# Splitting each weight chunk into high and low parts by halves of 512 columns

### Which function is being tuned?

```python
for i in range(DEPTH):
    u = x * (1 + scale) + shift
    y = mixer_dilated(u, a_w_in[j], a_w_out[j], rel_bias)   # or mixer_mla(u, ...)
    x = layernorm(DEEPNORM_ALPHA * x + gate * y, ln_g[i], ln_b[i])
...
for i in range(DEPTH_2):
    m = _conv_mixer(hn, ...)       # or _pool_mixer, _diff_attention
    x = x + _rms(m, g[1])
    f = (jax.nn.silu(xn @ w_gate) * (xn @ w_up)) @ w_down   # xn = _rms(x, g[2])
    x = x + _rms(f, g[3])
```

### What does the change do?

The copy and the subtraction of a chunk are each issued as two instructions of 512 columns. The semaphore hi_ready rises by two for a chunk; GpSimd waits for each half of its own. lo_ready rises once for a chunk as before, with the second half, so TensorE and SyncE wait as they did.

```diff
+HALVES = (slice(0, CW // 2), slice(CW // 2, CW))
...
     def split_hi(act, c0, step=0):
...
-        nc.scalar.activation(w_hi[:, slot, :], w_raw[:, slot, :], ACT.Copy).then_inc(hi_ready, 1)
+        for half in HALVES:
+            nc.scalar.activation(w_hi[:, slot, half], w_raw[:, slot, half], ACT.Copy).then_inc(hi_ready, 1)
...
             def four(i):
                 for s in range(RING):
-                    pool.wait_ge(hi_ready, i * RING + s + 1)
-                    nc.gpsimd.tensor_tensor(w_lo[:, s, :], w_raw[:, s, :], w_hi[:, s, :].bitcast(F32),
-                                            ALU.subtract).then_inc(lo_ready, 1)
+                    for h, half in enumerate(HALVES):
+                        pool.wait_ge(hi_ready, 2 * (i * RING + s) + h + 1)
+                        ins = nc.gpsimd.tensor_tensor(w_lo[:, s, half], w_raw[:, s, half], w_hi[:, s, half].bitcast(F32),
+                                                      ALU.subtract)
+                    ins.then_inc(lo_ready, 1)
```

### What did one profiled run look like?

How to read it: one execution, slowest core, us unless ns; L and a number is a source line. 1 busy time by engine, 2 the same in 40 slices (tenths; PEclk the granted TensorE clock), 3 DMA queues, 4 the chain that set the end, 5 groups by cost and what they waited for, 6 DMA issues and landing times.

```text
span 2952.8 us, 36120 instructions
## 1 busy us (share of the span) xinstructions
PE 2824.9 (96%) x13540; PEld 2364.3 (80%) x13540; DVE 1496.5 (51%) x2015; ACT 931.7 (32%) x1291; POOL 1128.0 (38%) x461
## 2 busy tenths in 40 slices
PE   6999999999999999998999999989999989999997
PEld 5888877888787888876888878977888878788886
DVE  4544556776765644137543057647443066564412
ACT  3333424663323222234222233323222232322222
POOL 1443224102342544432444433223444434344443
PEclk9999989999899999999999999999999999999999
DMA  7564223101232333331333322212333323233332
GB/s 261 172 191 140 71 75 118 37 22 58 72 100 64 109 98 94 106 119 51 105 94 100 105 81 75 71 50 79 99 98 96 105 78 100 79 96 96 94 105 93
DMA packets 106121, 284.95 MB, mean 97 GB/s; under 512 B 38669, under 2 KB 38797, under 8 KB 104675
## 3 DMA queue, kind: packets, MB, share of 16 engines
q1 hardware_dynamic: 99360, 257.64, 29.0%
q10 hardware_dynamic: 6643, 25.64, 2.4%
HBM read 280.98 MB, written 8.85 MB: 98 GB/s over the span
## 4 chain that ended last, share of the span: by engine, by line
issue 62%; POOL 25%; PE 12%; POOLq 1%; DVE 0%; DMA 0%; ACT 0%; ACTq 0%; DVEq 0%
POOL w_lo L579 25%; PE ps L425 4%; PE ps L427 4%; PE ps L426 4%; DMA hot<-in_onehot 0%; POOLq L578 0%; POOLq L166 0%; PE ps L593 0%; DVE x L2108 0%; DVE tmp L2102 0%; PE ps L470 0%; ACT w_hi L418 0%; PE ps L465 0%; PE ps L462 0%; ACTq L1219 0%
## 5 line engine op out<-in xcount | busy, mean ns | idle before, releaser
L579 POOL TENSOR_TENSOR w_lo<-w_raw,w_hi 128x1024 fp32r<-128x1024 f32 x452 | 1127.1, 2497 | 1811.3 <-ACT w_hi L418 1811.2
L425 PE MATMUL ps<-u_hi,w_hi 128*128 128x512 f32 x2240 | 891.5, 398 | 56.6 <-DVE u_lo L1912 38.0
L426 PE MATMUL ps<-u_lo,w_hi 128*128 128x512 f32 x2240 | 882.3, 394 | 0.0
L427 PE MATMUL ps<-u_hi,w_lo 128*128 128x512 f32 x2240 | 882.0, 394 | 0.0
L418 ACT ACTIVATE w_hi<-w_raw 128x1024 fp32r<-128x1024 f32 x452 | 474.8, 1054 | 804.4 <-PE ps L427 779.0
L425 PEld LDWEIGHTS ps<-u_hi,w_hi 128*128 128x128 f32 x2240 | 427.7, 191 | 153.6 <-DVE u_lo L1912 40.2
L426 PEld LDWEIGHTS ps<-u_lo,w_hi 128*128 128x128 f32 x2240 | 427.7, 191 | 90.0 <-issue 1.9
L427 PEld LDWEIGHTS ps<-u_hi,w_lo 128*128 128x128 f32 x2240 | 426.9, 191 | 90.6
L427 PE MATMUL ps<-h_hi,w_lo 128*128 128x512 f32 x704 | 273.9, 389 | 0.0
L425 PE MATMUL ps<-h_hi,w_hi 128*128 128x512 f32 x704 | 273.9, 389 | 0.0
L426 PE MATMUL ps<-h_lo,w_hi 128*128 128x512 f32 x704 | 273.9, 389 | 0.0
(11 more groups left out here) (288 smaller groups left out, 3360.8 us busy)
## 6 DMA issues: line engine op xcount, KB each, us to landing
w_raw<-in_stream SPq DMA_DIRECT2D x452, 512.0 KB, 3.6
late_ring<-in_ada_late ACTq DMA_DIRECT2D x32, 512.0 KB, 4.7
ada_ring<-in_ada SPq DMA_DIRECT2D x8, 1024.0 KB, 8.1
dilated_bias_rows<-dilated_bias SPq DMA_DIRECT2D x18, 244.1 KB, 5.2
band_a<-dilated_bias_rows SPq DMA_DIRECT2D x96, 28.0 KB, 2.0
x<-in_x SPq DMA_DIRECT2D x8, 256.0 KB, 6.3
bias_rows<-bias_scratch ACTq DMA_DIRECT2D x4, 512.0 KB, 7.5
out_yT<-x SPq DMA_DIRECT2D x8, 256.0 KB, 2.0
```

Of the source, the lines that this page charges most:

```text
L425: nc.tensor.matmul(o, w[0], v[0], start=start, stop=False)
L426: nc.tensor.matmul(o, w[0], v[1], start=False, stop=False)
L427: return nc.tensor.matmul(o, w[1], v[0], start=False, stop=stop)
L579: nc.gpsimd.tensor_tensor(w_lo[:, s, :], w_raw[:, s, :], w_hi[:, s, :].bitcast(F32), ALU.subtract).then_inc(lo_ready, 1)
```

### What were the times without the change?

| | |
|---|---|
| Median of three runs | 2956.84 us (2954.23 to 2957.26) |
| Profiled execution | 2954.7 us, span 2952.8 us |
| Granted TensorE clock, mean | 0.971 |
| TensorE matmuls (PE) | 2824.9 us busy (96%), 13540 instructions |
| VectorE (DVE) | 1496.5 us busy (51%), 2015 |
| ScalarE (ACT) | 931.7 us busy (32%), 1291 |
| GpSimd (POOL) | 1128.0 us busy (38%), 461 |

### What happened to the run time?

About level: a run takes 0.36% less time than it did.

The change made the kernel faster: a median of 2945.05 us (2940.18 to 2952.75, 13 runs) against 2956.51 us (2951.64 to 2961.36, 13 runs), a ratio of 0.9964 with a 95% interval of 0.9954 to 0.9974. The profiled execution has a span of 2939.5 us, 13.3 us less than that of the kernel before.

The account below looks back on a forecast made before the run. TensorE was taken to bound the kernel. Terms: 0 for steady stages, plus up to 2 us for attention stages and boundaries, minus up to 1 us from VectorE and the start; forecast 2957.3 us, range 2952 to 2964 us.

Parts of the forecast that it names:

- That TensorE bounds the kernel, and that splitting the weights runs ahead of it: Whole kernel: TensorE busy nearly all the span; only two waits, 9.4 us together, end on a low part from GpSimd.
- The cost on ScalarE of two copies for one: Each of 452 chunks: 1.27 us for two copies against 1.05, about 95 us busy time; nothing on the steady path.
- GpSimd's halves: GpSimd's weight subtractions: 2.5 us a whole chunk, each half estimated at 1.25 to 1.45 us, with no row to show it.
- The failed step: VectorE's h_hi cast, 2.23 us, seems held by GpSimd; halves may free it sooner; with the start, minus up to 1 us.
- the sentence about the cast: On VectorE's h_hi cast: TensorE does not wait on it, so freeing it sooner brings little.
- the term: VectorE freed sooner by halved GpSimd instructions: together with the kernel's start, minus up to 1 us in the sum.
- the one row with the largest sum: The row of VectorE's h_hi cast, averaging 2.23 us, near to one GpSimd subtraction.
- The 38.0 us that TensorE waited on u_lo at boundaries: Layer boundaries: TensorE's largest group of waits, seven of them, ends on VectorE's u_lo.
- The step that was called neutral: GpSimd's first half may start about 0.4 us sooner; low part ready within some 0.4 us of before, either way.

### Why was the prediction wrong?

The main cause of the outcome: certain VectorE instructions that begin while GpSimd's subtraction runs stand still until it ends (below, they are held), and some of those stood on TensorE's path. Halving GpSimd's instruction shortens the longest hold to about half where VectorE gets its turn after one half. With the subtraction alone in halves the kernel took 2939.8 us, a ratio of 0.9937 (0.9925 to 0.9949); with ScalarE's copy alone in halves it took 2955.6 us, 1.0000 (0.9991 to 1.0008). The change measured 2945.1 us, 0.9964 (0.9954 to 0.9974).

- **That TensorE bounds the kernel, and that splitting the weights runs ahead of it.** This held. TensorE was idle for 9.4 us on a low part before and for 8.8 us after, and splitting ScalarE's copies alone moved nothing.
- **The cost on ScalarE of two copies for one, estimated at 0.21 us a chunk and 95 us in all.** The direction was right and the size too large: its busy time rose by 41.5 us (474.8 to 516.3 us), 0.09 us a chunk, as two copies in a row took 1.14 us where one took 1.05. It was predicted to be mostly off the path, which it was.
- **GpSimd's halves, estimated at 1.25 to 1.45 us.** They took 1.39 us in the mean.
- **The failed step: that halves free VectorE sooner, but that TensorE does not wait on VectorE's h_hi cast in the feed-forward parts, so that this brings little, at most 1 us.** The hold was seen, and the sentence about the cast is true: with halves only inside the feed-forward parts the mean cast fell from 2.23 to 1.22 us and the time stayed, 1.0001 (0.9992 to 1.0010). What the term should have held is 6.1 us of idle time in the profiled pair, and 11.0 us where the subtraction alone was split. The mistake was to let the one row with the largest sum stand for all held instructions. The same hold lay on the addition of x at the pooling boundary (2.43 us, then 0.93 us), on the scaling of the latent attention's probabilities (1.84 us at most, then 1.47 us) and on an m_lo, the low part of an attention head's output (2.19 us, then 0.69 us), each with TensorE waiting behind it. The 38.0 us that TensorE waited on u_lo at boundaries stood in the prediction, but not that held instructions lie on the way to u_lo. The 6.1 us of idle time that TensorE lost in the profiled pair are a sum of such small terms: 2.2 us on the probabilities, 1.4 and 1.2 us on u_lo at boundaries and 1.5 us on m_lo of the attention heads, with 1.9 us given back on m_lo of the convolutions (the next point), and tenths elsewhere. With halves only outside the feed-forward parts, where the casts stay at 2.23 us, the ratio was 0.9937 (0.9923 to 0.9950), all of the gain that halves of the subtraction alone gave.
- **The step that was called neutral: a first half that starts 0.4 us sooner.** It costs. In the latent attention the earlier start put the second subtraction just ahead of VectorE's scaling, which then waited for nearly all of it (1.47 us, against 0.73 us where GpSimd starts later). With the change's halves, but GpSimd waiting for the whole high part, the ratio was 0.9941 (0.9927 to 0.9955), near to the 0.9937 with a whole copy. ScalarE's two copies stayed in it, so their cost is not what the change lost. Against the change's 0.9964 that is 0.0023, or 6.8 us of 2956.5, each taken against the kernel before on its own chip; the two intervals just touch, but that of the whole copy with halved subtractions (up to 0.9949) lies below that of the change (from 0.9954). Of the 6.8 us the profiles show 4.6 us as idle time of TensorE (107.2 against 102.6 us). In the feed-forward parts the earlier start also moved the hold to the multiplication ahead of the cast (0.75 to 1.65 us in the mean), which TensorE did not wait for.
- **What the prediction left out: TensorE's clock.** In the profiled pair, 6.1 of 13.3 us are shorter idle time, and about 7.1 us are 14.2 us less at 1.2 GHz. Over all runs the clock's share is smaller. The span times the mean granted clock, an estimate of the span at the full clock, averages 2867.2 us before and 2860.0 us for the change, so 7.2 of the 10.8 us between the mean times are not the clock's; with the subtraction alone in halves it averages 2853.9 us, so 13.3 of 17.0 us are not. Among the change's own runs the time went from 2940.2 us at a mean granted clock of 0.974 to 2952.8 us at 0.969, so most of its scatter is the clock's.

The Trainium skill, in "SBUF — State Buffer", section "Who interferes with whom", says that VectorE and GpSimd share a port pair which the first of them holds for a whole instruction, against VectorE instructions in a 2-port mode and, if GpSimd reads SBUF, against those with two SBUF inputs. These traces agree: the addition of x, with two inputs in SBUF, and the scaling of pb, with one, were held (2.43 and 1.83 us; pb are the latent attention's probabilities, and no row says in which mode their scaling ran). All eight of the 64 scalings that were held in the kernel before began while GpSimd's subtraction ran. The maximum over a PSUM bank that VectorE took inside the first half (from 536.29 us in the kernel after, GpSimd from 535.89 us) lasted the same 0.69 us as without GpSimd, and so did, in the kernel before, the 16 of 176 multiplications of a PSUM bank by rs_x in the feed-forward parts that began during a subtraction.

That chance shifts of TensorE's pauses moved its clock is not the cause: four kernels with halved or quartered subtractions where it matters have intervals that end below 0.996, and the two in which VectorE's critical instructions are held as long as before stayed at 1.000. Nor is it the sum of all held time: with four instructions of 256 columns VectorE's busy time fell by 224.3 us, with two of 512 by 102.0 us, and the estimate at the full clock is the same (2853.8 and 2853.9 us); with halves only inside the feed-forward parts it fell by 29.8 us with no gain. What stays open is why the clock is a little higher on average where TensorE idles less (0.9706 over 23 runs before, 0.9716 over the 13 of the change), and whether quarters are ever better than halves: their median is 6.1 us lower, but the intervals overlap.

### What carries over to other kernels?

Look for VectorE instructions whose duration is several times that of their fastest kin (0.49 against 1.84 us for one form here) and see whether a GpSimd instruction ends just before they do; what counts is not the sum of the holds but those with the tensor engine waiting behind them. Where GpSimd has slack, cutting its long instructions into shorter ones is a cheap cure: 0.63% for halves here, for 111 us more of GpSimd's busy time. Quarters cost 301 us more and were not shown to bring more than halves. Look also at what is held afterwards: the second piece may hold the next instruction instead. Starting a helper engine sooner is not free when it holds what a critical engine needs: starting it later was worth some 0.2%.

### What did the runs show of the hardware?

- Two copies of 512 columns in a row on ScalarE took 1.14 us against 1.05 us for one of 1024, less than the sum of two single durations (2 times 0.62).
- GpSimd's f32 subtraction (128 partitions) averaged 2.50 us for 1024 columns, 1.39 us for 512 and 0.82 us for 256, holds included; a second instruction thus adds 0.28 us (2 times 1.39 less 2.50) and each of the next two 0.25 us. By the medians (2.40, 1.29 and 0.74 us) each further instruction adds 0.18 us; the means take in instructions that lasted up to 3.37, 2.29 and 1.72 us.
- The same form of VectorE instruction, 512 columns of f32 scaled in place, took 0.49 us free, 0.73 us held by the end of one half, 1.47 us held by nearly the whole of a half, and 1.83 us held by a whole.
